# Head 0's gates inside its attention steps, mask rows of the last head at an earlier step, rotary sums of every head on VectorE

## The edit

Four edits. `summed_by_vector` is now true for all units but the first six of head 0, so VectorE also does the rotary sums of heads 1 to 7; each stands one step behind its unit, after the masks of that step. Head 0's gate and flip move into its steps 0 and 1 and the order of its units changes, with the normalization of the last tile of the layer's input (`dve_y`, eight operations) cut in three pieces. In head 6 the next head's gate and flip move from steps 14 and 18 to 13 and 15. And `dve_gates` ends with the comparison: ranks and choice are a function of their own, `dve_choice`, called one step later behind the masks.

```diff
-UNITS_FIRST = [("k", 0), ("v", 0), ("k", 1), ("v", 1), ("k", 2), ("v", 2), ("q", 2), ("k", 3), ("q", 3), ("q", 0), ("q", 1), ("v", 3)]
+UNITS_FIRST = [("k", 0), ("v", 0), ("k", 1), ("v", 1), ("k", 2), ("v", 2), ("q", 0), ("q", 1), ("q", 2), ("k", 3), ("q", 3), ("v", 3)]
...
 def summed_by_vector(h, u):
 
-    return h == 0 and u >= 6
+    return h > 0 or u >= 6
...
-    if i == 0 and h == 0:
-        x.append(("flip", 0))
+    if i < 2 and h == 0:
+        x.append(("gate", 0) if i == 0 else ("flip", 0))
...
-    if h < 7 and i == 14:
+    if h < 7 and i == (13 if h == 6 else 14):
         x.append(("gate", h + 1))
-    if h < 7 and i == 18:
+    if h < 7 and i == (15 if h == 6 else 18):
         x.append(("flip", h + 1))
...
-    order = [("unit", 0, u) for u in range(12)] + [("gate", 0)]
+    order = [("unit", 0, u) for u in range(12)]
...
-        pe_gate(e, 0)
         for i in range(AHEAD):
             pe_score(e, 0, i)
...
         e.tensor_tensor(out=cmpt[:, :, :, :], in0=gm[:, :, :].unsqueeze(2).to_broadcast([128, 8, 8, 8]),
                         in1=gm[:, :, :].unsqueeze(3).to_broadcast([128, 8, 8, 8]), op=ALU.is_gt).then_inc(gate.sem, 1)
+
+    def dve_choice(e, h):
         e.wait_ge(gate.sem, gate.at[h, "cmp"])
         e.reduce_sum(out=rank[:, :, :], in_=cmpt[:, :, :, :], axis=AX.X).then_inc(gate.sem, 1)
...
         for u in range(12):
             dve_unit(e, 0, u)
-            if u == 0:
-                dve_y(e, 1, 3)
-        dve_gates(e, 0)
+            if u in (2, 4, 6):
+                dve_y(e, 1, 3, (u - 2) // 2 * 3, (u - 2) // 2 * 3 + 3)
         dve_masks(e, 0, 0)
...
                 for c in chunks_in(h, i - 1) if i > 0 else []:
                     if c % 2 == 1:
+                        if c // 2 in rotated(h + 1):
+                            dve_rope_sum(e, h + 1, c // 2)
                         dve_key_sums_of(e, h + 1, c // 2)
                 for c in chunks_in(h, i):
                     if c % 2 == 1:
                         dve_unit(e, h + 1, c // 2)
+                for extra in extras_in(h, i - 1):
+                    if extra[0] == "gate":
+                        dve_choice(e, extra[1])
                 for extra in extras_in(h, i):
                     dve_extra(e, *extra)
```

## What the kernel has to compute

```
q, k = rope(q), rope(k)                      # x1*cos - x2*sin, x2*cos + x1*sin, per head of 128
k_mean = mean of k over each block of 256    # 8 blocks
gate = q . k_mean, only past blocks          # one score per query and past block
sel = top 3 of gate                          # blocks that a query may see, besides its own
out = softmax(q . k over the selected blocks and, causally, its own block) . v
```

## Where the time went without the edit

| | us |
|---|---|
| median of 3 runs (1767.97 to 1773.78) | 1769.53 |
| the profiled execution | 1759.17 |
| its span, core 7, the slowest | 1757.4 |
| spans of cores 0 to 6 | 1752.1, 1755.2, 1745.2, 1754.0, 1754.9, 1748.1, 1755.3 |
| TensorE busy | 1668.0 |
| VectorE busy | 1303.0 |
| ScalarE busy | 1006.6 |
| GpSimd busy | 249.1 |

### One profiled run, no edit

How to read it: one execution, slowest core, us unless ns; L and a number is a source line. 1 busy time by engine, 2 the same in 40 slices (tenths; PEclk the granted TensorE clock), 3 DMA queues, 4 the chain that set the end, 5 groups by cost and what they waited for, 6 DMA issues and landing times.

```text
span 1757.4 us, 30464 instructions; the slowest of 8 cores (1745.2 to 1757.4 us)
## 1 busy us (share of the span) xinstructions
PE 1668.0 (95%) x9650; PEld 834.8 (48%) x9650; DVE 1303.0 (74%) x2156; ACT 1006.6 (57%) x1615; POOL 249.1 (14%) x276
## 2 busy tenths in 40 slices
PE   6999999999999999999798989998899999999997
PEld 2454445444444444444466653665444444444445
DVE  4485557659996599977666666666699992599967
ACT  4441243239981188853476762776569870388832
POOL 0000000000001100000454541553000000100000
PEclk9999999999999999999899999999999999999999
DMA  7864454443213542221121233322022213522114
GB/s 154 171 111 64 70 79 74 71 59 45 38 25 47 100 69 37 30 68 25 19 53 40 57 55 63 53 59 58 1 38 47 34 26 46 90 37 37 26 49 144
DMA packets 46523, 104.01 MB, mean 59 GB/s; under 512 B 3424, under 2 KB 21856, under 8 KB 45984
## 3 DMA queue, kind: packets, MB, share of 16 engines
q0 software_dynamic: 20736, 68.17, 26.0%
q1 hardware_dynamic: 25632, 33.90, 7.1%
HBM read 159.59 MB, written 10.62 MB: 97 GB/s over the span
## 4 chain that ended last, share of the span: by engine, by line
PE 82%; DVE 4%; DMA 4%; ACT 4%; issue 4%; POOL 0%; DVEq 0%; SPq 0%; ACTq 0%; POOLq 0%
PE pb L738 17%; PE pair L738 17%; PE pair L664 6%; PE pb L759 4%; PE pair L759 4%; PE pair L807 4%; PE pb L807 4%; PE pb L716 3%; PE pb L903 3%; PE pair L716 3%; DMA mrep2d<-maskrows 3%; PE pair L650 3%; PE pb L650 3%; PE pb L862 2%; PE pair L931 2%
## 5 line engine op out<-in xcount | busy, mean ns | idle before, releaser
L738 PE MATMUL pair<-yT,wslot 128*128 128x512 bf16 x1408 | 311.4, 379 | 0.0
L738 PE MATMUL pb<-yT,wslot 128*128 128x512 bf16 x1408 | 311.2, 379 | 0.1
L1333 DVE SCALAR_TENSOR_TENSOR tu<-au,cst,tu 128x512 f32<-128x512 f32 x352 | 262.5, 746 | 15.2 <-ACT tu L1097 4.9
L1333 DVE SCALAR_TENSOR_TENSOR tg<-ag,cst,tg 128x512 f32<-128x512 f32 x352 | 261.7, 743 | 6.1 <-ACT tg L1097 5.3
L1555 POOL DMA_DIRECT2D wslot<-wts x134 | 72.8, 544 | 1207.2 <-PE pb L738 541.9
L738 PEld LDWEIGHTS pb<-yT,wslot 128*128 128x128 bf16 x1408 | 137.7, 98 | 166.5 <-issue 0.6
L738 PEld LDWEIGHTS pair<-yT,wslot 128*128 128x128 bf16 x1408 | 137.7, 98 | 166.1 <-issue 0.2
L1142 ACT ACTIVATE pT<-pair 128x1024 bf16<-128x1024 f32 (+1 forms) x160 | 149.0, 937 | 68.8 <-PE pair L931 66.4
L862 PE MATMUL pb<-yT,wslot 128*128 128x512 bf16 x480 | 120.7, 383 | 0.7 <-DVE mrow L1450 0.7
L664 PE MATMUL pair<-yT,wslot 128*128 128x512 bf16 x512 | 120.0, 379 | 1.2 <-ACT uT L1062 1.2
L1377 DVE TENSOR_TENSOR actT<-tg,tu 128x512 bf16<-128x512 f32 x176 | 119.7, 682 | 0.0
(11 more groups left out here) (169 smaller groups left out, 2572.7 us busy)
## 6 DMA issues: line engine op xcount, KB each, us to landing
wslot<-wts POOLq DMA_DIRECT2D x104, 512.0 KB, 6.4
wslot<-wts POOLq DMA_DIRECT2D x22, 352.0 KB, 4.9
mrep<-maskrows SPq DMA_DIRECT2D x8, 768.0 KB, 11.3
outT<-hT SPq DMA_DIRECT2D x6, 1024.0 KB, 4.2
hT<-xT SPq DMA_DIRECT2D x4, 1024.0 KB, 19.4
hT<-xT SPq DMA_DIRECT2D x2, 2048.0 KB, 25.1
mrep<-maskrows SPq DMA_DIRECT2D x8, 512.0 KB, 10.2
more<-wts POOLq DMA_DIRECT2D x10, 352.0 KB, 12.7
```

What stands on the lines that cost most here:

```text
L738: mm = e.matmul(pb[bank], lhsT=wu[:, k, b, :], rhs=yT[:, k, ts(tt)], start=k == 0, stop=k == 7)
L1333: e.scalar_tensor_tensor(out=t[:, i, :], in0=a[:, lo:lo + 512], scalar=cw(l, chunk, k), in1=t[:, i, :], op0=ALU.mult, op1=ALU.add).then_in ...
```

## A guess before measuring

With TensorE busy 95% of the span, only its standing or half-clock time could be won: 6.7 + 0 + 7.0 + 0.5 - 1.0 = 13.2 us off the profiled 1759.17, 1746.0; plus 10.4 to the median, 1756, range 1747 to 1768.

## On the chip

The kernel now needs 0.55% less time.

The changed kernel takes 1760.13 us, median of four runs (1758.43 to 1760.43), beside 1770.33 before: a ratio of 0.9945, 95% interval 0.9926 to 0.9963, 10.2 us less. The forecast was 1756, 13.5 us less, in a range of 1747 to 1768: the time lies in the range, and the forecast gain a little above the upper end of the measured one (13.1). In the later runs some executions were disturbed on the chip, so that ratios of undisturbed ones, not medians, are compared there.

A forecast was written before the change was run, and what follows sets the result against it.

The forecast's parts named there:

- The gates: Heads 0 to 5, step 16: masked block ready 1.5 us sooner, six waits of TensorE go, 6.7 us.
- the choice (1.23): Gate: the choice now stands behind the block of step 16, which so starts 1.23 us sooner.
- the hold of the comparison (0.88): Gate: the comparison is no longer held behind a GpSimd sum, 0.88 us sooner.
- Head 6 and head 7: Head 6: projections 1.9 us later against two waits removed, counted 0; head 7: mask-row wait and half clock go, 7.0 us.
- I take 0: VectorE, 56 moved sums: 34 to 66 us of added work fits its idle time, costing 0 with two exceptions.
- rival one: Steps 6 to 9: GpSimd's product delays a sum, blocks 0.9 us late in seven heads, 6 us, 1762; chance 0.22.
- late copies: Heads 1, 3 and 5: mask-row copy behind one more sum, 0.3 us later each, 1 us lost.
- its ends of 4 and minus 2: Head 0, forecast gain 0.5 us: 4 us if mask rows land sooner, minus 2 if their copy is late.
- the copy of the mask rows: Head 0: rows copied between 875.4 and 876.9 us, against 876.35 before, so they hardly move and bound the head.
- The new wait for mask rows at step 6: Head 0: first waits smaller, and a new wait for mask rows at step 6, as a sign of being right.
- Rival two: Heads 1, 2, 3, 5, 6: weight loads ahead make mask rows late, 3.5 us each, 17 together, 1773; chance 0.15.
- rival three: Head 0's start passes on 4 us, and rows of heads 1 and 3 land sooner behind weights: 1749; chance 0.16.

The follow-up runs named there:

- the split alone: Kernel before, with only the choice of every head cut off from the gate and put one step later behind the masks: ratio 0.9932.
- the last run: Changed kernel with step 11's sum later, head 0's choice back behind its comparison and all head 0's sums on VectorE: ratio 0.9902, 1741.05 us.
- the second execution: The changed kernel itself, unaltered, run and profiled again beside the kernel before: ratio 0.9917, largest stage 440.1 us.

## Review

### Why the prediction was right, and where it was not

**The gates.** Right in cause and near in size: the block of step 16 comes sooner and the wait goes. Two reasons were added up, the choice (1.23) and the hold of the comparison (0.88); the split alone shows that the first was enough. The hold was also a little less, 0.75, as the comparison takes 0.69 us when it is not held and not the 0.56 that was left behind GpSimd's end. Worked out were 6.7 us for six heads; a head gave 1.3, 7.8 for six.

**Head 6 and head 7.** Right: the chunk's wait for the scores' bank is 1.60 us where 1.9 was worked out, the rows of head 7 are there, and no half clock follows. Most of what that gave by itself was clock.

**The sums.** The step that failed is "I take 0". The durations were nearly right: 51 sums between 905 and 1215 us took 35.9 us on core 2, 0.70 each where 0.6 was worked out, and few were held. The order was not looked at closely enough: steps 6 to 9 were searched for places where a sum is late, and step 12 was where it hurt, 0.66 us in each of seven heads; to move that one sum gave 4.3 to 4.8 us over the stage. It is like rival one in that a sum makes TensorE wait, but this sum was not held, and it was a normalization that came late, not a masked block. At steps 7 to 9, where rival one looked for it, there is one new wait, 0.6 us on one core. Against it stand 1.7 us of row waits that the sums took away in the middle, where the prediction had charged 1.0 for late copies. Together, at full clock, the sums lost 1.5 us alone and 2.2 to 2.7 beside the other edits, where 1.0 stood in the sum.

**Head 0.** Forecast 0.5 us shorter, measured 1.2 longer (inside its ends of 4 and minus 2). That the mask rows bound this head was right: where more was won ahead of them, in the last run, VectorE waited for them. Two terms ahead of them were wrong. The normalizations were not priced as held: cut, they ran beside GpSimd, took 10.7 us and made TensorE wait 5.4, so the third score came 2.2 us earlier and not 4 to 5; with the sums off GpSimd it came 5.1 earlier. Their rule stood in the prediction for the sums. The Trainium skill (GPSIMD Engine Reference, Specifications) names contention between GpSimd and VectorE instructions with two SBUF inputs; the rows of the last run agree, 0.69 us for one normalization where it was 1.47 and 1.61. By that rule the sums were the smaller matter, as GpSimd has little left to do beside them. But this term is not what made the head longer: in one piece or freed, the normalizations left it as long at full clock.

The other term is the copy of the mask rows, which was put between 1.0 us earlier and 0.5 later. It came 1.5 us later on the mean, 42.1 us behind the first product of head 0's units and not 40.6; with head 0's edits alone it came 0.3 later, and the head was 1.5 us shorter. So the loss lies in what split and sums do in this head: without the sums of heads 1 to 7 it takes 69.5 us, with one of them later 69.7, with the choice back behind its comparison as well 69.1. How much belongs to each stays open at this size. The choice of head 0, behind a sum and a masked step, made TensorE wait 2.21 us at the flip, and a stretch at 0.62 of the clock follows (columns as in the earlier trace rows); with a wait of 1.2 us the half clock of head 0 was nearly as large, 4.9 us beside 5.1:

```profile
884.00:888.00 4.00, 3.03 (x13) 1.49 (x14) 1.79 (x6) 0.90 (x1) 0.00 (x0) 0.62 0.02 4
```

The new wait for mask rows at step 6 that was forecast did not come on most cores of the changed kernel (0.2 us at most on the mean): everything ahead of it was later. With head 0's edits alone, where the first selected block starts 1.9 us sooner, it did come, 0.3 to 1.5 us on six cores.

**Rival two.** What it described happened in each of heads 1 to 6, the first load 1.6 to 2.0 us ahead of the write, and write to reload at 4.1 to 5.8 us on core 2, more than its 3.61. Its price did not: on core 7 the reload landed in 5.3 to 8.1 us instead of 8.4 to 14.7. It counted the slow write and not the fast reload. Where the reload was not slow before, the rows did come later, in head 5 of core 2 14.1 us from write to landing instead of 9.2, which left two short waits there. That the weights ahead let the rows through was rival three's half, and it came: heads 1 and 3 hardly wait any more. The Trainium skill (DMA: Bandwidth & Descriptors, Issuing engines are not separate DMA queues) says that the transfers of all engines share the DMA engines; the landings of both, each slow when issued 0.5 to 1.5 us behind the other, agree.

**The total.** 13.2 us were worked out on core 7; its stage fell by 14.8. The time goes by the largest stages, and the largest fell by 12.4 and, in the second execution, 10.5, as other cores waited less for rows before (1.3 to 8.5 us, core 7 10.1) and had less to win. The 10.2 measured is near the latter; that the slowest core changes was charged with 0.6 only. That the sum came so near is in part luck: the gates gave more than was worked out, and the sums and head 0 took it away again.

### What to carry to other kernels

When work is moved to an engine with idle time, read the order around every instruction that somebody waits for, not only the stretches that look full: one sum of eight in the wrong slot cost more than the other seven together, and a one-line shift brought it back. Parts of a change that remove the same wait don't add up, so test them alone and together. Here the split alone gave as much as all four edits. And compare several executions by stage and core before reading a gain off two profiles.

### What the runs showed of the hardware

- Of two transfers that compete, the one issued first landed sooner: in head 2 of core 0 rows in 6.6 us and weights in 9.6 to 11.4 with the rows first, rows in 10.0 and weights in 5.2 to 7.3 with the weights first. Only the order was varied, not the sizes.
- A waiting DMA issue on GpSimd holds its arithmetic too: 10.06 us of it cost TensorE 5.02.
- The time lost to half clock differs between cores of one execution that run the same instructions: in the end of the stage 8.5 us on core 0 and 3.4 on core 2 before. Differences of a few us between single cores can't be read without it.
